# Weights laid out by the host, one unbroken piece per partition and load

## The diff under test

The host stores the weights in the order in which a load writes them: in a load of `[128, 8, 1024]` a partition reads 32 KB in one piece and writes 16 KB in one piece, where it had read eight rows of 4 KB. `w_ada`, `w_in`, `w_out`, `w_gate`, `w_up` and `w_down` are laid out so; `wqb`, `wkv` and `wf` keep their form. Order, sizes, buffers and waits of the loads stay. The last, half-wide block of `w_gate` and `w_up` still writes pieces of 256 columns.

```diff
-    wada_d = din("w_ada", [D, 6 * D])
+    wada_d = din("w_ada", [6, 128, 8, 1024])
-    win_d = din("w_in", [D, 960])
+    winu_d = din("w_in_u", [128, 8, 512])
+    winq_d = din("w_in_q", [128, 8, 448])
-    wout_d = din("w_out", [D, D])
-    wg_d = din("w_gate", [D, DFF])
-    wu_d = din("w_up", [D, DFF])
-    wd_d = din("w_down", [DFF, D])
+    wout_d = din("w_out", [128, 8, 1024])
+    wg_d = din("w_gate", [128, 8 * DFF])
+    wu_d = din("w_up", [128, 8 * DFF])
+    wd_d = din("w_down", [128, NFC, 1024])
...
-            e.dma_start(out=w[:], in_=wada_v[:, :, j * 1024:(j + 1) * 1024]).then_inc(done, 16)
+            e.dma_start(out=w[:], in_=wada_d[j]).then_inc(done, 16)
...
-        e.dma_start(out=win[:, :, 512:960], in_=winv[:, :, 512:960]).then_inc(l_win, 16)
-        e.dma_start(out=win[:, :, 0:512], in_=winv[:, :, 0:512]).then_inc(l_winu, 16)
+        e.dma_start(out=win[:, :, 512:960], in_=winq_d).then_inc(l_win, 16)
+        e.dma_start(out=win[:, :, 0:512], in_=winu_d).then_inc(l_winu, 16)
...
-            e.dma_start(out=wst[k % 2][0][:, :, 0:n], in_=wgv[:, :, fb * 512:fb * 512 + n]).then_inc(l_wg[k % 2], 16)
+            e.dma_start(out=wst[k % 2][0][:, :, 0:n], in_=wg_d[:, fb * 4096:fb * 4096 + 8 * n].rearrange("p (kc n) -> p kc n", kc=8)).then_inc(l_wg[k % 2], 16)
...
-                    e.dma_start(out=wd0[:, f0:f1, :], in_=wdv[:, f0:f1, :]).then_inc(l_wdn, 16)
+                    e.dma_start(out=wd0[:, f0:f1, :], in_=wd_d[:, f0:f1, :]).then_inc(l_wdn, 16)
...
-        "w_ada": f(inp["w_ada"][0]), "b_ada": f(inp["b_ada"][0]), "g4": f(g4),
+        "w_ada": f(inp["w_ada"][0].reshape(8, 128, 6, 1024).transpose(2, 1, 0, 3)), "b_ada": f(inp["b_ada"][0]), "g4": f(g4),
```

More of the change, by code:

```diff
@@ L384, in build @@
     atT = {b: psum[:, b, 0:256].bitcast(BF16) for b in (5, 6, 7)}
[L385 to L389, removed]
     def rotation(keys, n):
@@ L1440, in pool @@
         e.wait_ge(p_pv, 96)
-        e.dma_start(out=wout[:], in_=wout_d.rearrange("(kc p) n -> p kc n", p=128)).then_inc(l_wout, 16)
+        e.dma_start(out=wout[:], in_=wout_d).then_inc(l_wout, 16)
         e.dma_start(out=wf[:], in_=wf_d.rearrange("d (g m) -> d g m", g=4)).then_inc(l_wf, 16)
@@ L1446, in load_block @@
             n = cols(fb)
-            e.dma_start(out=wst[k % 2][0][:, :, 0:n], in_=wgv[:, :, fb * 512:fb * 512 + n]).then_inc(l_wg[k % 2], 16)
-            e.dma_start(out=wst[k % 2][1][:, :, 0:n], in_=wuv[:, :, fb * 512:fb * 512 + n]).then_inc(l_wg[k % 2], 16)
+            e.dma_start(out=wst[k % 2][0][:, :, 0:n], in_=wg_d[:, fb * 4096:fb * 4096 + 8 * n].rearrange("p (kc n) -> p kc n", kc=8)).then_inc(l_wg[k % 2], 16)
+            e.dma_start(out=wst[k % 2][1][:, :, 0:n], in_=wu_d[:, fb * 4096:fb * 4096 + 8 * n].rearrange("p (kc n) -> p kc n", kc=8)).then_inc(l_wg[k % 2], 16)
         def root(dst, ms, ms_done, ms_n, done):
@@ L1511, in pool @@
                     f0, f1 = ((0, 6), (6, 12), (12, 16))[n]
-                    e.dma_start(out=wd0[:, f0:f1, :], in_=wdv[:, f0:f1, :]).then_inc(l_wdn, 16)
+                    e.dma_start(out=wd0[:, f0:f1, :], in_=wd_d[:, f0:f1, :]).then_inc(l_wdn, 16)
                 else:
-                    e.dma_start(out=wd1[:], in_=wdv[:, 16:22, :]).then_inc(l_wdn, 16)
+                    e.dma_start(out=wd1[:], in_=wd_d[:, 16:22, :]).then_inc(l_wdn, 16)
             elif kind == "Z":
@@ L1674, in _prep, with blocks @@
     f = lambda a: np.ascontiguousarray(a, dtype=np.float32)
+    def blocks(w):
+        w = w.reshape(8, 128, DFF).transpose(1, 0, 2)
+        return f(np.concatenate([w[:, :, fb * 512:fb * 512 + cols(fb)].reshape(128, -1) for fb in range(6)], axis=1))
     w_in = inp["w_in"][0]
@@ L1691, in _prep @@
         "gkv_c": f(inp["g_kv_a"][0].reshape(1, 128).T),
-        "w_ada": f(inp["w_ada"][0]), "b_ada": f(inp["b_ada"][0]), "g4": f(g4),
-        "w_in": f(w_in_x), "w_q_b": f(wqb_x),
+        "w_ada": f(inp["w_ada"][0].reshape(8, 128, 6, 1024).transpose(2, 1, 0, 3)), "b_ada": f(inp["b_ada"][0]), "g4": f(g4),
+        "w_in_u": f(w_in_x[:, 0:512].reshape(8, 128, 512).transpose(1, 0, 2)), "w_in_q": f(w_in_x[:, 512:960].reshape(8, 128, 448).transpose(1, 0, 2)), "w_q_b": f(wqb_x),
         "w_kv": f(wkv),
-        "w_f": f(inp["w_fourier"][0].transpose(2, 0, 1).reshape(128, 512)), "w_out": f(inp["w_out"][0]),
-        "w_gate": f(inp["w_gate"][0]), "w_up": f(inp["w_up"][0]), "w_down": f(inp["w_down"][0]),
+        "w_f": f(inp["w_fourier"][0].transpose(2, 0, 1).reshape(128, 512)), "w_out": f(inp["w_out"][0].reshape(8, 128, 1024).transpose(1, 0, 2)),
+        "w_gate": blocks(inp["w_gate"][0]), "w_up": blocks(inp["w_up"][0]),
+        "w_down": f(inp["w_down"][0].reshape(NFC, 128, 1024).transpose(1, 0, 2)),
     }
```

## The program it belongs to

```python
mod = silu(c) @ w_ada + b_ada                    # (1024) -> 6 x 1024
sh_m, sc_m, gt_m, sh_f, sc_f, gt_f = split(mod, 6)
h = rms_norm(x, g_pre_mix) * (1 + sc_m) + sh_m   # 2048 tokens, and 256 of context
u_f, q_a, kv_a, kr = split(h @ w_in)             # 1024 -> 928
y = concat([fourier_mix(u_f), mla_attention(q_a, kv_a, kr)]) @ w_out
x = x + gt_m * rms_norm(y, g_post_mix)
h2 = rms_norm(x, g_pre_ffn) * (1 + sc_f) + sh_f
x = x + gt_f * rms_norm((silu(h2 @ w_gate) * (h2 @ w_up)) @ w_down, g_post_ffn)
```

## The kernel as it stood

| | |
|---|---|
| median of three runs | 949.56 us |
| profiled execution, its own time | 950.96 us |
| span of its slowest core (core 3) | 949.4 us |
| TensorE busy, share of the span | 876.3 us, 92% |
| software queue (weights) | 37792 packets, 46.47 MB, 32.8% of 16 engines |
| hardware queue (all other transfers) | 17184 packets, 51.73 MB, 16.1% of 16 engines |

### One profiled run, no edit

The page is one execution under the profiler, slowest core; times in us unless marked ns, Lnnn a source line. Parts: engine busy times, 40 slices in busy tenths (PEclk is TensorE's granted clock), DMA queues, the critical chain, the costliest instruction groups (busy, mean ns, idle before and its releaser), DMA issues.

```text
span 949.4 us, 18242 instructions; the slowest of 8 cores (937.5 to 949.4 us)
## 1 busy us (share of the span) xinstructions
PE 876.3 (92%) x6495; PEld 444.7 (47%) x6495; DVE 332.0 (35%) x563; ACT 458.8 (48%) x697; POOL 185.7 (20%) x206
## 2 busy tenths in 40 slices
PE   1668888899999999999999999999999999999997
PEld 1333343565555555555544444444444444444443
DVE  0226767773324455555444222211112112221112
ACT  3047765799989999999544211111111111111111
POOL 3053312000000232323234100012331000000322
PEclk9969999799989999999999999999999999999999
DMA  8994906355622262212635899667322553410232
GB/s 177 186 231 126 207 21 103 80 117 133 101 44 90 47 156 90 90 64 91 116 111 93 163 144 144 101 95 138 122 99 79 89 77 56 74 17 1 89 133 89
DMA packets 55063, 99.37 MB, mean 105 GB/s; under 512 B 3376, under 2 KB 32560, under 8 KB 54848
## 3 DMA queue, kind: packets, MB, share of 16 engines
q0 software_dynamic: 37792, 46.47, 32.8%
q1 hardware_dynamic: 17184, 51.73, 16.1%
HBM read 125.58 MB, written 16.78 MB: 150 GB/s over the span
## 4 chain that ended last, share of the span: by engine, by line
PE 85%; DMA 4%; DVE 4%; issue 3%; ACT 2%; POOL 1%; DVEq 0%; another core or an unknown queue 0%; SPq 0%; POOLq 0%; ACTq 0%
PE ps L880 16%; PE ps L867 16%; PE ps L862 16%; PE ps L671 12%; PE ps L695 7%; PE ps L562 6%; PE ps L761 4%; DMA win<-w_in 3%; PE ps L832 2%; PE ps L730 1%; DMA QT<-Rq 1%; PE ps L847 1%; PE ps L754 1%; ACT junk L902 1%; PE ps L629 1%
## 5 line engine op out<-in xcount | busy, mean ns | idle before, releaser
L994 ACT ACTIVATE PT<-ps 128x1024 bf16<-128x1024 f32 x230 | 228.3, 1032 | 15.2 <-PE ps L671 11.5
L671 PE MATMUL ps<-QT,KT 96*128 96x512 bf16 x512 | 165.8, 388 | 2.1 <-ACT PT L994 1.6
L862 PE MATMUL ps<-h2T,wst 128*128 128x512 bf16 x704 | 166.3, 379 | 1.4 <-ACT sg L1011 1.3
L867 PE MATMUL ps<-h2T,wst 128*128 128x512 bf16 x704 | 166.3, 379 | 0.6 <-DVE act L1346 0.6
L1011 ACT ACTIVATE sg<-ps 128x512 f32<-128x512 f32 x88 | 52.5, 597 | 219.9 <-PE ps L862 219.9
L880 PE MATMUL ps<-wd,act 128*128 128x512 bf16 x704 | 152.3, 379 | 2.3 <-DVE act L1346 2.3
L1346 DVE TENSOR_TENSOR act<-sg,ps 128x512 bf16<-128x512 f32 x88 | 60.4, 686 | 216.3 <-PE ps L867 213.5
L695 PEld LDWEIGHTS ps<-Vt,PT 128*128 128x128 bf16 x1840 | 86.6, 99 | 64.7 <-issue 20.6
L880 PEld LDWEIGHTS ps<-wd,act 128*128 128x128 bf16 x704 | 68.8, 98 | 85.8 <-issue 3.2
L867 PEld LDWEIGHTS ps<-h2T,wst 128*128 128x128 bf16 x704 | 68.8, 98 | 83.9 <-issue 1.1
L862 PEld LDWEIGHTS ps<-h2T,wst 128*128 128x128 bf16 x704 | 68.4, 98 | 83.0 <-issue 2.3
(11 more groups left out here) (183 smaller groups left out, 806.5 us busy)
## 6 DMA issues: line engine op xcount, KB each, us to landing
wst<-w_gate POOLq DMA_DIRECT2D x10, 1024.0 KB, 11.0
wst<-w_up POOLq DMA_DIRECT2D x10, 1024.0 KB, 15.2
xst<-x SPq DMA_DIRECT2D x16, 512.0 KB, 10.0
wring<-w_ada POOLq DMA_DIRECT2D x4, 2048.0 KB, 19.3
p7x<-x SPq DMA_DIRECT2D x16, 512.0 KB, 4.1
x1s<-p7x SPq DMA_DIRECT2D x16, 512.0 KB, 2.9
p7x<-x1s SPq DMA_DIRECT2D x16, 512.0 KB, 3.9
out<-p7x SPq DMA_DIRECT2D x15, 512.0 KB, 2.9
```

Source lines behind the costliest of these rows:

```text
L671: s = e.matmul(pb(n % 5), lhsT=k_of(h, n % 18), rhs=QTl[tq][0:96, h, :], start=True, stop=True)
L862: m = e.matmul(pb(6), lhsT=wst[k % 2][0][:, kc, fi * 128:(fi + 1) * 128], rhs=h2T[:, kc, tok:tok + 512], start=kc == 0, stop=kc == 7)
L867: m = e.matmul(pb(7), lhsT=wst[k % 2][1][:, kc, fi * 128:(fi + 1) * 128], rhs=h2T[:, kc, tok:tok + 512], start=kc == 0, stop=kc == 7)
L994: e.activation(out=pt_of(m)[:], in_=psum[:, n0 % 5:n0 % 5 + k, :].rearrange("p a b -> p (a b)"), func=AF.Exp).then_inc(a_exp, 1)
```

## Timing with the edit

Run time went up by 0.61%.

| | before | after |
|---|---|---|
| median of ten runs | 948.94 us | 955.0 us |
| profiled execution: span of the slowest core | 949.4 us | 955.9 us |
| mean granted clock of the eight cores | 0.985 | 0.985 |
| software queue | 37792 packets, 32.8% | 11296 packets, 27.8% |
| TensorE busy | 876.3 us | 872.0 us |

The ratio of after to before is 1.0061 (95% interval 1.0044 to 1.0079): slower by about 0.0061 x 949 = 5.8 us. The same bytes move in less than a third of the packets, in less time of the DMA engines, and the kernel takes longer. TensorE's instructions are the same, and so is its granted clock as a mean over the whole span; what is added is waiting at the start.

A forecast was written before the change was run, and what follows sets the result against it. Load queues limit the start; from 480 us TensorE is busy almost without a gap. First projection near 59 us instead of 34, half coming back, net loss 12 us: 962 us, range 944 to 974.

The forecast's parts named there:

- Turns by pieces: At the start, the two load queues take turns by pieces, not bytes; after the change a weight turn is 7 to 16 KB.
- Four whole loads ahead of the first projection: Four x tiles land with wsc, both parts of win and wsh, 6.2 MB; first projection near 59 us instead of 34.
- Half comes back: Half the first projection's delay returns, because wsh and the remaining weights have landed by then; net loss 12 us.
- Long pieces bring little: Whole loads keep 148 GB/s as far as bytes set it, so little is expected from longer pieces as such.

## Afterwards

### Why the prediction was right in its direction and wrong in its size

In what follows wsc and wsh are the first two loads of `w_ada`, 2 MB each as written, win is the tile into which `w_in` is loaded in two parts between them, and x tiles 0 to 3 and 4 to 7 make up the first and the second block of tokens.

**The main cause.** The load queues of GpSimd and SyncE take turns on the DMA engines, one piece for one piece, whatever a piece holds. The change made the pieces of wsh 16 KB instead of 2 KB, and the x tiles of the second block, which load beside it, fell behind it: from 38 to 50 us x moved 0.50 MB instead of 1.81. Averaged over the cores their last transposes start at 65.6 us instead of 57.6, and TensorE waits. With wsc and wsh put back into rows and every other load left whole, the kernel took 950.47 us against 949.56 before (ratio 0.9993, 0.9974 to 1.0012); with wsc alone put back, wsh staying whole, 955.71 (1.0058, 1.0040 to 1.0076), nearly the whole loss of 1.0061; with wsh alone put back 950.67 (1.0002, 0.9987 to 1.0018). Averaged over the eight cores instead of taking the slowest, it was 943.8 us before and 947.5 as changed, 941.4 with both put back, 948.3 with wsc alone put back and 943.5 with wsh alone put back. So against the kernel with both in rows a whole wsh costs 6.9 us and a whole wsc 2.1; both together cost 6.1, so the two do not add up.

**Turns by pieces: right.** This was read before the change from a load of 1 KB that took 1.6 us, as long as eight weight pieces of 2 KB at 221 ns. That price was taken from a stretch, 24 to 34 us, in which win was loading: its 1571 weight packets moved 1.46 MB, 0.93 KB each and not 2 KB. It holds by luck: from 20 to 24 us, when the small loads were on their way, 296 pieces of 2 KB and 294 of the other queue shared the 16 engines, 4 x 16 / 296 us or 216 ns for a pair. The queue counts show it directly: from 8 to 16 us 324 weight packets against 318 others before, 72 against 70 after, with x moving 0.29 MB instead of 1.17. Nor do longer runs of one queue hide in these counts: from 4 to 8 us of the changed kernel, in which an engine moved one or two of wsc's pieces, there were 26 weight packets and 26 others. The Trainium skill, in "DMA: Bandwidth & Descriptors", section "Queues, rings and completion order", says that a DMA engine goes round the queues that have work and changes over at packet boundaries, a packet being some 9 to 17 descriptors as a rule. The going round agrees with these traces. In size they differ from it: a turn here was one recorded piece, of 0.9, 2 or 16 KB alike.

**Four whole loads ahead of the first projection: wrong, and the step that failed.** The prediction paired tile 0 with wsc, tiles 1 and 2 with the two parts of win and tile 3 with wsh, and put the first projection near 59 us. It came at 36.7, 3.8 us late instead of 25. The change does not make the loads of `w_in` unbroken: the two parts of win are written into column slices of one tile with rows of 960, so each row of a slice stays a piece of its own, 896 bytes or 1 KB, however whole the host stores it. While win loaded, x had 248 turns in 4 us and tiles 1 to 3 caught up by 27 us. Given two tiles of its own, so that it is written whole as well, win did what was forecast: the x tiles were taken up at 22, 29, 37 and 51 us, the first projection came at 60.2, and the kernel took 972.62 us. That the destination counts is also what the Trainium skill says, in "DMA: Bandwidth & Descriptors", section "Rules for kernel authors": the shape of the SBUF tile decides the structure of descriptors. The 0.9 KB pieces of win agree.

**Half comes back: wrong too.** Of the 25 us that it put on the first projection the prediction let about half return, for a net 12. Where that delay really arose, with win written whole, it was 27 us at the first projection, 25.5 at the second block's last transposes and 22 in the time (1.0232). The second block's squares and transposes come behind the first block's projections in the program, and so pass the delay on; and of the waits for wsh and for the second part of `w_in`, which were to be saved, TensorE had at most 2.1 us on any core before. The two errors pulled opposite ways, and that 962 stood only 7 us above the measured 955 is luck: the 5.8 us came by a path that the sum did not have.

**What was not looked at: the second block.** The prediction followed the x tiles of the first block alone. In the kernel as changed the first projection is 3.8 us late, and with wsh put back and wsc whole, where it is 4.9 us late, the slowest core's time shows no loss against the kernel before (1.0002) and the average over the cores 2.1 us against the kernel with both in rows. Nearly the whole loss comes from tiles 4 to 7, issued at 33 us, when the long pieces of wsh were next in the other queue.

**Long pieces bring little: right for the time of the slowest core.** The DMA engines' share for the same weights fell from 32.8% to 27.8%, and the loads of `w_gate` landed in 8.6 us instead of 11.0. TensorE waited for none of them, and with wsc and wsh in rows the slowest core's time did not move (0.9993). Averaged over the cores that kernel took 2.4 us less than the one before.

**What stays open.** Averaged over the cores of the profiled executions the attention scores start 8.3 us late, but the spans are only 4.8 us longer (947.2 against 942.4). The stretch from the scores to the first output projection took 135.6 us before (130.7 to 141.5 by core), 132.0 after, and 131.8 with wsc and wsh in rows. That goes with TensorE's granted clock there, a mean of times at its full and at its half level. Before, five cores were granted 0.94 to 0.98 and took 133.8 to 141.5 us, the other three 0.99 to 1.00 and 130.7 to 132.3. After, seven were granted 1.00 and took 130.1 to 133.4, and one 0.97 and took 137.2. Why fewer cores fell to the lower level is not shown; the whole loads in that stretch, the later start or chance may have done it. The mean of 0.985 over the span, the same in both, hides this. The clock is still no cause of the loss: ahead of the scores it was a little lower after the change (0.92 against 0.94), but the scores are hardly later, by 8.3 us, than the transposes before them, by 8.0, and these waited for x.

### What to carry to other kernels

Where two load queues share the DMA engines turn by turn, the length of a piece is a priority: making one queue's pieces eight times as long took three quarters of the other's bytes here (0.29 MB instead of 1.17 in 8 us), and the load that the next stage waits for should not be the one with the short pieces. Lengthen pieces where nothing urgent loads beside them, and leave them short where it does; ordering the loads by their need is another way, not tried here. To know how long a piece is, look at both ends of the load: a column slice of a wider tile stays cut up, whatever the host does.

### What the runs showed of the hardware

Pieces of 16 KB written (32 KB read) were moved as one recorded packet each and not divided for a waiting queue: from 8 to 16 us, 72 of them took 91.5% of the 16 engines, and the 70 pieces of x between them 11.8%. With 11296 weight packets instead of 37792, GpSimd's issue of a `w_gate` load took 658 ns on average instead of 943. The small loads show the same turns: in the changed kernel the 1 KB one landed at 30.3 us, 1.2 us after the one ahead of it, since by then win was loading in short pieces; with win written whole the small loads landed only at 53 to 57 us.
